# A two-layer recurrent trunk on one core: two output tiles moved behind the chunk loop, a convolution's state load merged into the next block, and squares summed on VectorE

## The chip, the core and the metric

The kernel runs on one core of a Trainium2 chip. The metric is the device time of one execution in microseconds (us), the median of three runs. Everything is float32 unless said otherwise. PE is TensorE's matmul queue, PEld its weight loads, DVE is VectorE, ACT is ScalarE, POOL is GpSimd, SP is SyncE, which here only issues DMAs.

## The reference

One step of a two-layer trunk for 256 prompt tokens and 8 sequences of 8 sample tokens (320 token columns in all, width 2048).

```python
def rmsnorm(x, g): ...            # x / sqrt(mean(x*x over the 2048 features) + 1e-6) * g
for layer in range(2):
    x = x + mixer(rmsnorm(x))     # layer 0: RG-LRU and gated linear attention; layer 1: mLSTM
    x = x + hier_moe(rmsnorm(x))  # 16 experts, two per token
y = rmsnorm(x)

# layer 0's mixer ends in
y = concatenate([ya, yb]) @ w_out          # ya from the RG-LRU, yb from the gated linear attention
# layer 1's mixer begins with
xm, z = split(xn @ w_up); xc, new_buf = causal_conv(xm, conv_buf, conv_w, conv_b); xc = silu(xc)
```

`causal_conv` has four taps, so each of the 8 sequences brings three earlier rows (`conv_buf`, 24 rows of 4096) that add to its first three tokens.

## The kernel before

Activations lie feature-major: 128 features on the partitions, 320 tokens along them, 16 chunks of features. The program is a row of blocks. Inside a block each engine runs its own list of instructions and waits on semaphores; at its end all engines meet, and the next block begins. The blocks that matter are, in order: `gla` (layer 0's attention and output projection), `moe` for layer 0, `conv.begin` and `linear` (the first blocks of `mlstm`), and, at the end, `moe` for layer 1.

**gla.** TensorE walks through 8 chunks of prompt tokens, and sample sequence c rides along with chunk c. A step is: two pairs of outer products for the prompt state (`outer`, L1630), one tile of the output projection (`project_out(2c)`, L1591, 8 matmuls of 128x128 by 320, which the trace lists as 16 instructions), the readouts for the prompt chunk (L1644) and for the sample sequence (L1653), two more pairs of outer products, and another tile, `project_out(2c+1)`. The 16 tiles of the steps multiply `ya`, which is ready early; each goes to PSUM bank 7 and is added to the residual by VectorE (`add_out`, L1724), and the next tile waits for that addition. The outer products alternate between banks 5 and 6 and are taken up by VectorE (L1739 for the prompt, L1747 for the sample sequence). After step 7 VectorE finishes the head norm: it reduces the squares that ScalarE made of the readouts (L1728), takes the root with ScalarE (L1695), inverts it, and scales `o_n` (ScalarE L1698, VectorE L1764). TensorE turns `o_n` (L1666, 20 transposes), VectorE multiplies it into the gate (L1772), and then TensorE runs 16 more tiles with `yb` (t from 16 to 31). SP loads the weights of `w_out` as 16 units of 1 MB, two tiles each, in three buffers; unit u waits until unit u-3 is used up (`out_done`, L1561).

**Norm.** `Norm` is used by both `moe` calls and by the `linear` of `mlstm`. ScalarE squares the 16 chunks of the residual (L225) into two buffers in turn. TensorE multiplies each square with a matrix of ones and accumulates (L232), which sums over the partitions and the chunks at once, and frees the buffer. VectorE scales the sum (L237), ScalarE takes the root (L227), VectorE inverts it (L239) and scales 16 chunks of x (L242).

**moe.** SP's list begins with four small loads and the first 13 of the weight units (two DMAs of 512 KB each). Before unit 13 SP stores the normalised tokens to DRAM (`x_rows`, L556), when ScalarE has copied them out of PSUM (L819), and waits for that and for the first gather. POOL gathers the tokens of an expert pair from `x_rows` (L623) after `source_kept` (routing done, set by VectorE's L981) and `rows_stored`. The expert matmuls start from the gathered tokens.

**mlstm.** `conv.begin` is a block of its own: SP loads the 24 state rows (L372), TensorE turns them in 32 transposes into banks 0 and 1 (L377), VectorE spreads the bias (L383) and adds the state's share (`add_state`, L397 and L400, three rounds). Then comes the block of `linear`: SP loads eight weight slots of 1 MB, the norm runs, and TensorE multiplies (L306), with ScalarE and VectorE convolving behind it. PSUM bank 7 takes the norm's sum; the projection uses all eight banks.

The order of everything above is written out by hand.

Of the kernel before, what the change touches and what calls it, by code (L numbers as in the profile page):

```python
# [102 lines left out]
@contextmanager  # L103
def signal(m, name):

    yield m.signals.take()
    m.signals.held -= 1
# [100 lines left out]
class Norm:  # L208
# [5 lines left out]
    def __init__(self, m, ctx, gain, at, out):  # L214
        self.m, self.gain, self.at, self.out = m, gain, at, out
        self.sq = view(m.arena, 20480, 2, T)
        self.rstd = view(m.arena, 20480 + 2 * T, T)
        self.squared, self.summed, self.root, self.normed = (
            ctx.enter_context(signal(m, name)) for name in ("squared", "summed", "root", "normed"))
# [26 lines left out]
def linear(nc, m, weights, kc, rhs, copy_to=None, conv=None, norm=None):  # L246
# [15 lines left out]
    with ExitStack() as ctx:  # L262
# [8 lines left out]
        norm = Norm(m, ctx, *norm, m.XN) if norm else None  # L271
        block = ctx.enter_context(nc.Block())

        @block.sync
        def _(sp):
# [3 lines left out]

            for s in range(used_slots):  # L280
                load(0, s)
# [55 lines left out]
        def _(dve):  # L337
            if norm:
                norm.vector(dve)
            if copy_to is not None:  # L340
# [22 lines left out]
class Conv:  # L363
# [39 lines left out]
    def begin(self, nc, state, rows, tmp):  # L403

        m = self.m
        with signal(m, "state_in") as state_in, signal(m, "turned") as turned, nc.Block() as block:
            @block.sync
            def _(sp):
                self.load_state(sp, state, rows, state_in)

            @block.tensor
            def _(pe):
                pe.wait_ge(state_in, 16)
                self.turn_state(pe, rows, 0, turned)

            @block.vector
            def _(dve):
                self.spread_bias(dve)
                dve.wait_ge(turned, 1)
                self.add_state(dve, 0, tmp)  # L420
# [36 lines left out]
def moe(nc, m, I, O, layer):  # L457
# [61 lines left out]
    with ExitStack() as ctx:  # L519
# [374 lines left out]
        def _(dve):  # L894
            norm.vector(dve)
            bc = [P, 3, 4]
# [618 lines left out]
def gla(nc, m, I, O, stored):  # L1515
# [34 lines left out]
    with ExitStack() as ctx:  # L1550
# [27 lines left out]
        def _(pe):  # L1578
            def project_out(t):
# [55 lines left out]
            for c in range(NCH):  # L1635
# [4 lines left out]
                project_out(2 * c)  # L1640
# [19 lines left out]
                project_out(2 * c + 1)  # L1660
# [41 lines left out]
        def _(dve):  # L1702
# [17 lines left out]
            def add_out(t):  # L1720
                dve.wait_ge(out_done, t + 1)
                x = m.x[:, t % 16, :]
                bank = 7 if t < 16 else 6 + t % 2
# [6 lines left out]
            for c in range(NCH):  # L1730
# [10 lines left out]
                add_out(2 * c)  # L1741
# [8 lines left out]
                add_out(2 * c + 1)  # L1750
# [449 lines left out]
def mlstm(nc, m, I, O):  # L2200
# [4 lines left out]
    conv.begin(nc, I["state_mlstm_conv"], view(m.arena, 0, DI), view(m.ring, 0, IC, B, 3))  # L2205
    linear(nc, m, I["l1_w_up"][0][:, 0:DI], DC, lambda k: m.XN[:, k, :],
           copy_to=lambda n: xm[:, bass.ds(n, 1), :].squeeze(1), conv=conv, norm=("norm_mix_g", DC))
# [542 lines left out]
```

## Time and profile before

| what | us |
|---|---|
| median of three runs | 3223.09 (3222.06 to 3224.28) |
| the profiled execution | 3223.03 |
| its span, first to last instruction | 3221.2 |
| PE busy | 2865.9 (89%) |
| DVE busy | 989.3 (31%) |
| ACT busy | 507.9 (16%) |
| TensorE's mean granted clock, share of full | 0.937 |

A busy share is a mean over all blocks. The blocks follow each other with a meeting of all engines between, so what a change is worth has to be read inside a block: which work ends last there. The chain of waits of the page covers only the last block here; for the earlier ones the timeline and the idle times in it are read. In a timeline an idle time in square brackets stands before the instruction, with what ended it.

### The profile page before, as it was taken

The numbers are of one execution on the slowest core, as the hardware profiler recorded it, in microseconds if no ns is written. First come the engines' busy times: TensorE is split into PE (matmuls) and PEld (weight loads), VectorE is DVE, ScalarE is ACT, GpSimd is POOL, SyncE is SP. The second block draws the span as 40 slices with busy tenths as digits, with TensorE's granted clock in tenths as the row PEclk, the third lists the DMA queues.
The fourth block names the chain that finished last, engine by engine and source line by source line (L and its number), as shares of the span: only waits on it lengthen the run. The fifth ranks groups of instructions, "written<-read, shape, count | busy, mean of one in ns | idle before, by whom it ended". The sixth has DMA issues, their size and how long they took to land. (4 is left out here: it accounts for less than half of the span.)

```text
span 3221.2 us, 34972 instructions
## 1 busy us (share of the span) xinstructions
PE 2865.9 (89%) x13359; PEld 1627.2 (51%) x13359; DVE 989.3 (31%) x1999; ACT 507.9 (16%) x886; POOL 95.0 (3%) x150
## 2 busy tenths in 40 slices
PE   8999999989995999999978879997997996989993
PEld 5676766533332777666753254454445443543331
DVE  2102133211113222210045564455456453221113
ACT  2002210211112011001021131122113110131111
POOL 0000000000000000000000000000000000000001
PEclk9999999989996999999988779998998998989996
DMA  5333433588995432343419929956993994489996
GB/s 151 107 114 118 134 119 109 191 314 347 359 405 197 132 124 84 101 142 121 127 41 397 418 102 352 407 212 231 402 365 106 396 409 166 159 328 388 347 381 237
DMA packets 297233, 752.24 MB, mean 234 GB/s; under 512 B 45696, under 2 KB 105676, under 8 KB 287412
## 3 DMA queue, kind: packets, MB, share of 16 engines
q1 hardware_dynamic: 282348, 677.48, 57.3%
q0 software_dynamic: 8960, 65.02, 5.1%
q10 hardware_dynamic: 5792, 7.90, 0.7%
q8 instruction: 92, 1.51, 0.2%
q14 instruction: 41, 0.34, 0.0%
HBM read 676.70 MB, written 199.44 MB: 272 GB/s over the span
## 5 line engine op out<-in xcount | busy, mean ns | idle before, releaser
L2667 DVE SCALAR_TENSOR_TENSOR ring<-ring,small,psum 128x512 f32<-128x512 f32 x512 | 355.7, 743 | 406.1 <-PE psum L2609 405.4
L1257 PE MATMUL psum<-x_norm,ring 128*128 128x320 f32 x1280 | 349.2, 435 | 0.0
L1257 PEld LDWEIGHTS psum<-x_norm,ring 128*128 128x128 f32 x1280 | 244.6, 191 | 103.0 <-issue 3.1
L2013 PE MATMUL psum<-x_norm,ring 128*128 128x320 f32 x1024 | 279.0, 435 | 6.3 <-DMA ring<-in_l_w_up 6.3
L306 PE MATMUL psum<-x_norm,ring 128*128 128x320 f32 x1024 | 278.5, 435 | 4.0 <-DVE x_norm L242 4.0
L2013 PEld LDWEIGHTS psum<-x_norm,ring 128*128 128x128 f32 x1024 | 195.3, 191 | 88.7 <-DMA ring<-in_l_w_up 6.8
L306 PEld LDWEIGHTS psum<-x_norm,ring 128*128 128x128 f32 x1024 | 196.0, 191 | 86.6 <-issue 6.4
L2609 PE MATMUL psum<-ring 72*128 72x512 bf16 x512 | 182.7, 406 | 31.2 <-DVE ring L2667 22.2
L701 PE MATMUL psum<-ring,x_norm 128*64 128x512 f32 x896 | 197.6, 596 | 0.0
L2598 PE MATMUL psum<-ring,x_norm 128*32 128x256 f32 x2048 | 172.9, 411 | 27.2 <-DMA ring<-in_state_mlstm_C 26.4
L701 PE MATMUL psum<-arena,x_norm 128*64 128x512 f32 x768 | 171.8, 602 | 3.6 <-DMA arena<-in_moe_w_up 3.6
L2609 PEld LDWEIGHTS psum<-ring 72*128 72x128 bf16 x512 | 38.5, 97 | 182.1 <-DVE ring L2667 110.1
L701 PEld LDWEIGHTS psum<-ring,x_norm 128*64 128x64 f32 x896 | 63.4, 138 | 123.3 <-issue 123.0
L1028 DVE TENSOR_TENSOR arena<-arena,psum 128x256 f32<-128x256 f32 x26 | 10.9, 421 | 366.4 <-ACT arena L862 366.4
L2598 PEld LDWEIGHTS psum<-ring,x_norm 128*32 128x32 f32 x2048 | 41.4, 110 | 138.1 <-issue 95.4
L701 PEld LDWEIGHTS psum<-arena,x_norm 128*64 128x64 f32 x768 | 54.9, 139 | 110.6 <-issue 110.6
L2589 PE MATMUL psum<-arena,spare 128*128 128x320 f32 x384 | 107.3, 432 | 0.0
L2589 PE MATMUL psum<-arena 128*128 128x320 f32 x384 | 107.3, 432 | 0.0
L728 PE MATMUL psum<-arena 128*64 128x512 f32 x448 | 98.6, 592 | 3.8 <-DMA arena<-in_moe_w_down 3.8
L1591 PE MATMUL psum<-arena,x_norm 128*128 128x320 f32 x352 | 100.5, 443 | 0.0
L728 PE MATMUL psum<-ring,arena 128*64 128x512 f32 x384 | 88.5, 615 | 13.3 <-DMA ring<-in_moe_w_down 13.3
L431 DVE TENSOR_SCALAR arena<-arena,params (+1 forms) x40 | 16.7, 416 | 261.9 <-ACT arena L323 178.0
(456 smaller groups left out, 2890.2 us busy)
## 6 DMA issues: line engine op xcount, KB each, us to landing
ring<-in_state_mlstm_C SPq DMA_DIRECT2D x256, 512.0 KB, 7.6
out_s_m_C<-ring SPq DMA_DIRECT2D x256, 512.0 KB, 7.1
ring<-in_l_w_up SPq DMA_DIRECT2D x64, 1024.0 KB
ring<-in_moe_w_gate SPq DMA_DIRECT2D x112, 512.0 KB
ring<-in_moe_w_up SPq DMA_DIRECT2D x112, 512.0 KB
arena<-in_moe_w_down SPq DMA_DIRECT2D x112, 512.0 KB
arena<-in_moe_w_gate SPq DMA_DIRECT2D x96, 512.0 KB
arena<-in_moe_w_up SPq DMA_DIRECT2D x96, 512.0 KB
```

The costliest lines, as they stand in the source:

```text
L306: mm = pe.matmul(m.psum[:, cb * TPB + t, 0:T], slots[:, s, k, t * P:(t + 1) * P], rhs(g * KPS + k), start=(g == 0 and k == 0), stop=(g == ...
L431: dve.tensor_scalar(y[:, 0:T_P], x[:, 0:T_P], w, self.m.prm[:, bass.ds(c + self.b, 1)], ALU.mult, ALU.add)
L701: mm = pe.matmul(m.psum[64 * i:64 * i + 64, 0, :], x_t[:, 4 * s + c, 64 * i:64 * i + 64], w[:, :, c, :], start=(s == 0 and c == 0), stop=( ...
L728: mm = pe.matmul(m.psum[64 * i:64 * i + 64, 4 + n, :], hid_t[:, k, 64 * i:64 * i + 64], w[:, n * 512:(n + 1) * 512], start=(k == 0), stop= ...
L1028: dve.tensor_tensor(hid, act_g, m.psum[:, 0, FE:2 * FE], ALU.mult).then_inc(hid_done, 1)
L1257: mm = pe.matmul(m.psum[:, t, 0:T], slots[:, s, k, t * P:(t + 1) * P], m.XN[:, KPS * s + k, :], start=(s == 0 and k == 0), stop=(s == SLOT ...
L1591: mm = pe.matmul(m.psum[:, bank, 0:T], units[u % 3][:, k, P * (t % 2):P * (t % 2) + P], proj[:, rows + k, :], start=(k == 0), stop=(k == 7))
L2013: mm = pe.matmul(m.psum[:, t, 0:T], slots[:, s, k, t * P:(t + 1) * P], m.XN[:, KPS * s + k, :], start=(s == 0 and k == 0), stop=(s == SLOT ...
L2589: mm = pe.matmul(m.psum[:, 7, 0:T], down[odd][:, k, r * P:(r + 1) * P], xm[:, (h - 1) * HC + k, :], start=(k == 0), stop=(k == HC - 1))
L2598: mm = pe.matmul(m.psum[32 * j:32 * j + 32, 0, 256 * half:256 * half + 256], q_one[odd][:, c, :], c_slot[:, c, j * 256:(j + 1) * 256], sta ...
L2609: pe.matmul(m.psum[:, 5 + e, :], k72[odd][0:ROWS72, c, :], v72[odd][0:ROWS72, 4 * e:4 * e + 4, :], start=True, stop=True).then_inc(outer, 1)
L2667: dve.scalar_tensor_tensor(part_c, part_c, wcol[:, h, bass.ds(b, 1)], m.psum[:, 5 + e, :], ALU.mult, ALU.add).then_inc(updated, 1)
```

## The change

1. In `gla`, tiles 14 and 15 (the two of step 7) are issued behind the chunk loop, ahead of the transposes of `o_n`. Tile 15 goes to bank 5 and waits for the last outer product to be taken up instead of for the addition of tile 14. VectorE's two additions go behind the scaling of `o_n`, ahead of the multiplication into the gate.
2. The block of `conv.begin` goes. Its work becomes part of the block of `linear`: SP issues the state rows ahead of the weight slots; TensorE turns them (banks 4 and 5) ahead of the norm's matmul; VectorE sums the squares, spreads the bias, adds the state's share, and then goes on with the norm. TensorE waits for `state_added` ahead of the projection, and the buffer for the products lies in `spare` instead of `ring`.
3. In `Norm`, VectorE adds the 16 squares one after the other, each addition followed by a drain, into a buffer that takes the first square directly; TensorE multiplies the total once with the ones. ScalarE's square c waits (from c = 3 on) for addition c-2. `vector` is split in two: the additions, and `scale` (the rest).

```diff
 class Norm:
     def scalar(self, act):
         for c in range(DC):
-            if c >= 2:
-                act.wait_ge(self.summed, c - 1)
-            act.activation(self.sq[:, c % 2, :], self.m.x[:, c, :], ACT.Square).then_inc(self.squared, 1)
+            if c >= 3:
+                act.wait_ge(self.added, c - 2)
+            out = self.sq[:, c % 2, :] if c else self.total
+            act.activation(out, self.m.x[:, c, :], ACT.Square).then_inc(self.squared, 1)
     def tensor(self, pe):
-        for c in range(DC):
-            pe.wait_ge(self.squared, c + 1)
-            pe.matmul(self.m.psum[:, 7, 0:T], self.m.ones[:, :], self.sq[:, c % 2, :], start=(c == 0),
-                      stop=(c == DC - 1)).then_inc(self.summed, 1)
+        pe.wait_ge(self.added, DC)
+        pe.matmul(self.m.psum[:, 7, 0:T], self.m.ones[:, :], self.total, start=True, stop=True).then_inc(self.summed, 1)
     def vector(self, dve):
-        dve.wait_ge(self.summed, DC)
+        for c in range(1, DC):
+            dve.wait_ge(self.squared, c + 1)
+            dve.tensor_tensor(self.total, self.total, self.sq[:, c % 2, :], ALU.add).then_inc(self.added, 1)
+            dve.drain()
+        dve.drain().then_inc(self.added, 1)
+
+    def scale(self, dve):
+        dve.wait_ge(self.summed, 1)
...
 def linear(...):                                  # SyncE
+            if conv:
+                conv.load_state(sp, conv.state, conv.rows, conv.state_in)
             for s in range(used_slots):
                 load(0, s)
...                                                # TensorE
+            if conv:
+                pe.wait_ge(conv.state_in, 16)
+                conv.turn_state(pe, conv.rows, conv.bank, conv.turned)
             if norm:
                 norm.tensor(pe)
+            if conv:
+                pe.wait_ge(conv.state_added, 1)
...                                                # VectorE
             if norm:
                 norm.vector(dve)
+            if conv:
+                conv.spread_bias(dve)
+                dve.wait_ge(conv.turned, 1)
+                conv.add_state(dve, conv.bank, conv.tmp)
+                dve.drain().then_inc(conv.state_added, 1)
+            if norm:
+                norm.scale(dve)
...
 def gla(...):                                     # project_out(t), TensorE
                 if t < 16:
-                    if t:
+                    if 0 < t < 15:
                         pe.wait_ge(out_added, t)
-                    bank, rows = 7, GA
+                    if t == 15:
+                        pe.wait_ge(taken, 8 * NCH)
+                    bank, rows = 7 if t < 15 else 5, GA
...                                                # the chunk loop, TensorE
-                project_out(2 * c)
+                if c < NCH - 1:
+                    project_out(2 * c)
...
-                project_out(2 * c + 1)
+                if c < NCH - 1:
+                    project_out(2 * c + 1)
+            project_out(14)
+            project_out(15)
             for k in range(5):
                 pe.wait_ge(scaled_act, k + 1)
...                                                # VectorE: the same two conditions on add_out, and
                                  ALU.mult).then_inc(scaled_dve, 1)
+            add_out(14)
+            add_out(15)
             dve.wait_ge(gated, 1)
...
 def mlstm(...):
-    conv.begin(nc, I["state_mlstm_conv"], view(m.arena, 0, DI), view(m.ring, 0, IC, B, 3))
+    conv_state = (I["state_mlstm_conv"], view(m.arena, 0, DI), view(m.spare, 0, IC, B, 3), 4)
```

## Rows read from the trace of the kernel before

**Rows 1.** Timeline, end of `gla`: start us, duration, engine, line, operation, [idle before].
```profile
514.87 4.57 PE L1591 MATMUL psum<-arena,x_norm 128*128 128x320 f32 x16
519.37 0.64 PE L1644 MATMUL psum<-ring 128*32 128x256 f32 x8
...
521.54 1.73 DVE L1747 SCALAR_TENSOR_TENSOR arena<-arena,small,psum 128x256 f32<-128x256 f32 x4 [1.57 <-PE psum L1630]
522.29 4.57 PE L1591 MATMUL psum<-arena,x_norm 128*128 128x320 f32 x16
...
527.48 1.87 DVE L1728 TENSOR_REDUCE small<-arena 128x2 f32<-128x512 f32 x3
...
531.68 4.50 PE L1666 MATMUL psum<-ident,arena 128*128 128x128 f32 x20 [4.81 <-DVE arena L1764]
533.02 3.95 DVE L1772 TENSOR_TENSOR arena<-arena,psum 128x256 f32<-128x256 f32 x10
537.05 8.88 PE L1591 MATMUL psum<-arena,spare 128*128 128x320 f32 x32 [0.87 <-DVEq L1774]
```

**Rows 2.** Busy time by stretch: us, then PE, PEld, DVE, ACT, POOL, PEclk, DMA share, GB/s.
```profile
531.68:536.20 4.52, 4.50 (x20) 4.10 (x20) 4.24 (x12) 0.80 (x3) 0.00 (x0) 0.50 0.00 0
1046.60:1052.00 5.40, 5.40 (x10) 3.46 (x11) 5.40 (x13) 0.00 (x0) 0.00 (x0) 0.50 1.05 388
2685.80:2687.55 1.75, 0.01 (x1) 0.00 (x0) 1.62 (x4) 0.52 (x2) 0.00 (x0) 1.00 0.00 0
```

**Rows 3.** Timeline, `moe` of layer 0: transposes at full clock.
```profile
635.13 1.97 PE L654 MATMUL psum<-ident,x_norm 128*128 128x128 f32 x16
```

**Rows 4.** Timeline, `conv.begin` and the start of `linear` in `mlstm`.
```profile
1015.43 1.23 DVE L383 COPY arena<-params 128x2048 f32<-128x2048 f32 x1 [1.39 <-PEq L93]
1019.81 3.60 PE L377 MATMUL psum<-ident,arena 24*128 24x24 f32 x32 [6.23 <-DMA arena<-in_state_mlstm_conv]
1023.45 1.31 DVE L397 TENSOR_TENSOR ring<-psum,params 128x128 f32<-128x128 f32 x6 [6.79 <-PE psum L377]
...
1028.23 0.62 DVE L400 TENSOR_TENSOR arena<-arena,ring 128x256 f32<-128x256 f32 x1
...
1029.19 0.83 ACT L225 ACTIVATE arena<-x_resid 128x320 f32<-128x320 f32 x2 [21.08 <-PEq L406]
...
1042.64 0.49 DVE L237 TENSOR_SCALAR arena<-psum 128x320 f32<-128x320 f32 x1 [13.79 <-PE psum L232]
...
1046.59 63.74 PE L306 MATMUL psum<-x_norm,ring 128*128 128x320 f32 x226 [3.99 <-DVE x_norm L242]
```

**Rows 5.** Timeline, `mlstm`: VectorE operations of 128x320 with drains between.
```profile
1673.55 0.49 DVE L2491 TENSOR_TENSOR arena<-arena,ring 128x320 f32<-128x320 f32 x1
1674.12 2.15 DVE L2493 RECIPROCAL arena<-arena 128x320 f32<-128x320 f32 x1
```

**Rows 6.** Timeline, the norms of the two `moe` blocks.
```profile
608.11 0.83 ACT L225 ACTIVATE arena<-x_resid 128x320 f32<-128x320 f32 x2 [75.64 <-PEq L93]
...
620.77 0.49 DVE L237 TENSOR_SCALAR arena<-psum 128x320 f32<-128x320 f32 x1 [14.02 <-PE psum L232]
...
2788.51 0.83 ACT L225 ACTIVATE arena<-x_resid 128x320 f32<-128x320 f32 x2 [80.90 <-PEq L262]
...
2799.97 0.49 DVE L237 TENSOR_SCALAR arena<-psum 128x320 f32<-128x320 f32 x1 [11.76 <-PE psum L232]
```

**Rows 7.** Timeline, the first gather of each `moe`; then line L981 by itself.
```profile
657.35 1.13 POOL L623 DMA_INDIRECT x_norm<-x_rows,small  x1 [48.97 <-DMA x_rows<-arena]
...
2838.86 1.02 POOL L623 DMA_INDIRECT x_norm<-x_rows,small  x1 [50.09 <-DMA x_rows<-arena]
...
L981 DVE CAST small<-psum x2: 172/172/172, 655.5 to 2835.2; 128x13 int32<-128x13 f32 x2
```

**Rows 8.** Busy time by stretch, `moe` of layer 0: columns as in rows 2.
```profile
616.00:654.00 38.00, 26.48 (x132) 14.68 (x131) 18.79 (x65) 15.99 (x23) 0.00 (x0) 0.85 1.02 411
...
655.60:656.00 0.40, 0.00 (x0) 0.00 (x0) 0.33 (x3) 0.00 (x0) 0.00 (x0) 0.50 0.05 20
```

More of the change, by code:

```diff
@@ L216, in __init__ @@
         self.sq = view(m.arena, 20480, 2, T)
-        self.rstd = view(m.arena, 20480 + 2 * T, T)
-        self.squared, self.summed, self.root, self.normed = (
-            ctx.enter_context(signal(m, name)) for name in ("squared", "summed", "root", "normed"))
+        self.rstd = self.total = view(m.arena, 20480 + 2 * T, T)
+        self.squared, self.added, self.summed, self.root, self.normed = (
+            ctx.enter_context(signal(m, name)) for name in ("squared", "added", "summed", "root", "normed"))
     def scalar(self, act):
         for c in range(DC):
-            if c >= 2:
-                act.wait_ge(self.summed, c - 1)
-            act.activation(self.sq[:, c % 2, :], self.m.x[:, c, :], ACT.Square).then_inc(self.squared, 1)
+            if c >= 3:
+                act.wait_ge(self.added, c - 2)
+            out = self.sq[:, c % 2, :] if c else self.total
+            act.activation(out, self.m.x[:, c, :], ACT.Square).then_inc(self.squared, 1)
         act.wait_ge(self.root, 1)
@@ L243, in vector, with linear @@
                                      self.rstd, ALU.mult, ALU.mult).then_inc(self.normed, 1)
-def linear(nc, m, weights, kc, rhs, copy_to=None, conv=None, norm=None):
+def linear(nc, m, weights, kc, rhs, copy_to=None, conv=None, conv_state=None, norm=None):
     kg = kc // KPS
@@ L271, in linear @@
         norm = Norm(m, ctx, *norm, m.XN) if norm else None
+        if conv:
+            conv.prepare(m, ctx, *conv_state)
         block = ctx.enter_context(nc.Block())
@@ L339, in _ @@
                 norm.vector(dve)
+            if conv:
+                conv.spread_bias(dve)
[4 more added lines that the diff above has]
+                norm.scale(dve)
             if copy_to is not None:
@@ L401, in add_state, with prepare @@
             dve.drain()
[L403 to L420, printed above, removed]
+    def prepare(self, m, ctx, state, rows, tmp, bank):
+        self.state, self.rows, self.tmp, self.bank = state, rows, tmp, bank
+        self.state_in, self.turned, self.state_added = (ctx.enter_context(signal(m, n)) for n in (
+            "state_in", "state_turned", "state_added"))
     def convolve(self, dve, first, count):
@@ L895, in _ @@
             norm.vector(dve)
+            norm.scale(dve)
             bc = [P, 3, 4]
@@ L1722, in add_out @@
                 x = m.x[:, t % 16, :]
-                bank = 7 if t < 16 else 6 + t % 2
+                bank = (7 if t < 15 else 5) if t < 16 else 6 + t % 2
                 dve.tensor_tensor(x, x, m.psum[:, bank, 0:T], ALU.add).then_inc(out_added, 1)
@@ L1740, in _ @@
                                                      ALU.add).then_inc(taken, 1)
-                add_out(2 * c)
+                if c < NCH - 1:
+                    add_out(2 * c)
                 b = c
@@ L1749, in _ @@
                                                  ALU.add).then_inc(taken, 1)
-                add_out(2 * c + 1)
+                if c < NCH - 1:
+                    add_out(2 * c + 1)
                 dve.drain()
@@ L2204, in mlstm @@
     conv = Conv(m, xm, xc, IC, "l1_conv_w", "l1_conv_b", IC // (2 * TPB), True, leave=1)
-    conv.begin(nc, I["state_mlstm_conv"], view(m.arena, 0, DI), view(m.ring, 0, IC, B, 3))
+    conv_state = (I["state_mlstm_conv"], view(m.arena, 0, DI), view(m.spare, 0, IC, B, 3), 4)
     linear(nc, m, I["l1_w_up"][0][:, 0:DI], DC, lambda k: m.XN[:, k, :],
-           copy_to=lambda n: xm[:, bass.ds(n, 1), :].squeeze(1), conv=conv, norm=("norm_mix_g", DC))
+           copy_to=lambda n: xm[:, bass.ds(n, 1), :].squeeze(1), conv=conv, conv_state=conv_state, norm=("norm_mix_g", DC))
     wq, wk, wv = (view(m.small, IC * QB * i, IC, QB) for i in range(3))
```

## The prediction

> **What bounds the kernel now.** The page's busy shares come first: TensorE is busy 89% of the span, so where it stands idle is where there is time to win. They are means over blocks, so the timeline of the blocks that the change touches comes next, read for idle times of TensorE and for what ended them. There are three kinds of place. At the end of `gla` TensorE stands for 4.81 us, from the end of tile 15 to the first transpose, then turns `o_n` in 4.50, then stands 0.87 more, while VectorE and ScalarE finish the head norm one after the other [rows 1]. At the start of `mlstm` it does nothing that the next layer needs for 31 us: block start at 1015.43, first projection matmul at 1046.59, with the state's preparation and then the norm in series [rows 4]. In each `moe` a norm, whose sum alone takes about 12 us, runs ahead of the routing [rows 6]; but there the first gather, which starts the expert work, ended its wait on the store of `x_rows`, not on the routing [rows 7], and the DMA engines were full at 411 GB/s ahead of it [rows 8]. So two of the three places are bound by the chain that the change shortens, and the third by transfers.
>
> **Part 1, the moved tiles.** Tile 14 took 519.37 - 514.87 = 4.50 us; the readouts and outer products between the two tiles 522.29 - 519.37 = 2.92; tile 15 again 4.5, to 526.87 [rows 1]. Without the tiles the 2.92 us start at 514.87 and end at 517.79, and the two tiles then fill 517.79 to 526.8: TensorE's work up to there only changes its order. VectorE's last take-up (L1747) was at 521.54; it moves up by 4.50 to 517.04 and ends at 518.77. In before the reductions then had to wait for the addition of tile 15 and began at 527.48, and the first transpose followed 4.20 later, at 531.68 [rows 1]. In after they begin at about 518.9, so `o_n` is ready to turn from 523.1 on, and its other four pieces follow while TensorE still multiplies. The 4.81 us of idle time go entirely. The wait of tile 15 for the last take-up (518.77) comes 3.5 us before that tile starts; if it were late, the 20 transposes behind it would be too.
>
> The transposes start at 526.87. In before they ran at half clock, 4.50 us for 20 [rows 2]; without the idle time ahead of them the clock should hold, and by 16 in 1.97 at full clock [rows 3] they take 2.5. VectorE is late next: two additions of 0.49 (the second cannot start before tile 15 ends: 526.9 to 527.4), and then ten multiplications into the gate, 3.95 us [rows 1], the first of them when four transposes are done (527.5). They end at 531.5, and the first `yb` tile starts 0.08 later, at 531.6 instead of 537.05. **Gain 5.45 us.** Bounds: with the transposes at half clock the last of them ends at 531.4 and the last pair of multiplications at 532.4, a gain of 4.6; with the additions free, 5.9. SP's queue: the two state stores and the prompt state's store issue 4.5 us earlier; unit 10 waits for tile 15, which ends at the same time as before, and its weights are needed at t = 20, four tiles (17 us) after 531.6. Nothing there moves the end.
>
> **Part 2, the merged state load.** Before: block start 1015.43; the state rows land and are turned by 1023.41 (1019.81 + 3.60); `add_state` runs from 1023.45 to 1028.85 (5.40); the next block begins at 1029.19 with the squares; their sum is ready at 1042.64; and 3.95 us of scaling, root and inversion lead to the first projection matmul at 1046.59 [rows 4]. After, all on one VectorE list from 1015.43: two squares 0.83 and a hand-off 0.04 (as from 1023.41 to 1023.45), 15 additions, the bias 1.23 + 0.08, `add_state` 5.40 + 0.1, and the 3.95. The matmul of the total, the transposes and the landing lie beside this, and so does the one table load for the root, since ScalarE is free once it has squared.
>
> An addition of two 128x320 operands with a drain behind it does not stand in this place, but in `mlstm`: from one start to the next 1674.12 - 1673.55 = 0.57 [rows 5]. 15 of them are 8.55. Bounds: 0.49 each (the drain free) gives 7.35; 0.65 (a late square each time) 9.75. I take 0.57, the row of the same operation and drain. ScalarE's square, 0.42 in a pair [rows 4], is shorter, and two buffers let it run one ahead.
>
> Sum: 1015.43 + 0.87 + 8.55 + 1.31 + 5.50 + 3.95 = 1035.6, against 1046.59: **gain 11.0 us**, between 9.8 and 12.2. The state must be turned by 1026.2, where `add_state` starts. With the landing as before it is at 1023.4, a margin of 2.8 us. Its DMA is now followed by eight weight slots on the same queue. In these rows no load runs beside it; I take the old landing, since it is issued first, and the late landing is a rival. The slots are issued 13.8 us earlier, the matmul 11.0, so they have more time than before.
>
> The clock: in before the first projection matmuls ran at half clock for 5.40 us, some ten matmuls [rows 2], which cost 2.7. TensorE is idle longer ahead of them in after, but it can't run below half, so I take the same loss; none at all would be 2.7 more gain, and half as long again 1.35 less. The Trainium skill, "TensorE: Matmul & The Clock Gate", section "Part 1: The HAM clock gate", says that the array gets half of its clock pulses after it has been idle, which speaks against taking 16 matmuls out of a norm to the benefit of another engine. By that rule the loss would be new; by the row it is paid already.
>
> **Part 3, squares summed on VectorE, in the two `moe`.** Sum phase before: 620.77 - 608.11 = 12.66 and 2799.97 - 2788.51 = 11.46 [rows 6]. After: 0.83 + 0.04 + 8.55 + one matmul, about 1.3 (two instructions of 0.54 at half clock [rows 2] and hand-offs, an estimate) = 10.7. So the norms end 2.0 and 0.8 us earlier. But the gather waits for `x_rows`, and that store stands on SP's queue behind 13 weight units (13.6 MB) that were issued at the block's start, whatever the norm does; with its own 2.6 MB they fill 411 GB/s for 39.5 us, which is the stretch that rows 8 shows full. `source_kept` came at 655.5 and 2835.2, the gathers at 657.35 and 2838.86 [rows 7]. **Gain 0**, at most 2.0 + 0.8 if the routing did decide, and a loss only if the norm grew by over 1.7 and 3.5 us. Weights past the 13th unit wait for the gather, so nothing else starts earlier.
>
> **Sum.** 5.45 + 11.0 + 0 = 16.45. Every block starts when the one before ends, so what a block gains the end gains. The profiled execution took 3223.03, 0.06 below the median: 3223.03 - 16.45 = 3206.6, for the median too.
>
> **Rivals.** (a) *The clock falls in the new gap of `gla`.* Between the last transpose (529.4) and 531.6 TensorE stands 2.2 us. If the clock falls there, the first `yb` tiles lose as the projection did, 2.7 us: 3209.3. Against it: 1.75 us of idle time later in the trace left it at 1.00 [rows 2]; for it: 4.81 did not. 13%.
>
> (b) *The routing decides the gathers after all*, and the 2.8 us count: 3203.8. For it: in layer 0 only 1.7 us lie between `source_kept` and the gather, and the DMA engines were nearly empty from 655.6 [rows 8]. 10%.
>
> (c) *The state rows land behind the weights.* At 388 GB/s [rows 2] eight slots and the rows take 22.6 us, so they land near 1039, and the projection starts 13.1 later (transposes, `add_state`, scaling), 5.5 after the old time: the whole gain of part 1 is gone, 3223.1. Equal to before from a landing at 1039; no gain in this part from 1033.5. Against it: the rows are issued first. The Trainium skill, "DMA: Bandwidth & Descriptors", section "Queues, rings and completion order", says that on each DMA engine descriptors are consumed in ring order, which speaks against this rival too; no run here shows both loads together. 4%.
>
> (d) *Squares and additions don't overlap, and the kernel gets slower.* The place is the loop of two buffers in all three norms. Serial, a chunk costs 0.42 + 0.57 and two hand-offs of 0.08 (as from 536.97 to 537.05 [rows 1]): 1.15. Then `mlstm` gains 11.0 - 15 x 0.58 = 2.3, the sum phases are 19.4 instead of 12.66 and 11.46, and past the margins of 1.7 and 3.5 the gathers lose 5.1 and 4.5: 3223.03 - 5.45 - 2.3 + 9.6 = 3224.9. It decides from about 1.11 a chunk; 0.2% slower needs 1.25. Against it: two buffers, and a square shorter than an addition. 4%.
>
> **How the numbers follow.** The forecast, 3206.6 with its own range of 3204 to 3209, gets 69%; (a) 13, (b) 10, (c) 4, (d) 4. About 0.2% (6.4 us) is what a measurement of this kernel can tell from no change. Faster by more than that: forecast, (a) and (b), 92%. Within: (c) and most of (d), 6%. Slower by more: 2%. Range 3202.5 to 3211: from (b) with the additions at 0.49 to (a) with them at 0.65.
>
> **What would show it.** In the trace of after: the transposes L1666 follow tile 15 without a gap and take about 2.5 us, and `yb` starts some 4.8 us after tile 15 instead of 10.2. In `mlstm` the first projection matmul comes about 20.2 us after the block's start, `add_state` starts with no wait, additions are 0.57 apart. In `moe` L237 comes 10.7 us after the first square, and the gather comes as long after it as before (49.2 and 50.4 us). The prediction is wrong if the gathers move with the norm, if additions are over 0.65 apart, if VectorE waits for the turned state, or if the half clock shows at the first `yb` tiles.

## The result, and the profile after

| | before | after |
|---|---|---|
| median of three runs, us | 3223.09 (3222.06 to 3224.28) | 3200.45 (3200.4 to 3203.6) |
| the profiled execution, us | 3223.03 | 3203.6 |
| its span, us | 3221.2 | 3201.8 |
| TensorE's mean granted clock | 0.937 | 0.934 |

The ratio is 0.9929, with an interval of 0.9914 to 0.9943: 22.6 us less. The forecast was 3206.6 with a range of 3202.5 to 3211: direction and mechanism held, and the time lies 2.05 us below the low end.

Line numbers moved: `project_out` is L1602 now, the transposes L1681, the multiplications L1791, `add_out` L1739, the reductions L1743, the squares L226, the additions L237, the scaling of the sum L243, the state's transposes L399, `spread_bias` L405, `add_state` L419 and L422, the projection L321, the gather L631 and `source_kept`'s conversion L990.

The end of `gla` in the timeline of after (start us, duration, engine, line, operation, idle time before and what ended it):

```profile
518.11 8.88 PE L1602 MATMUL psum<-arena,x_norm 128*128 128x320 f32 x32
519.18 1.87 DVE L1743 TENSOR_REDUCE small<-arena 128x2 f32<-128x512 f32 x3
...
526.83 2.35 PE L1681 MATMUL psum<-ident,arena 128*128 128x128 f32 x20
527.03 0.49 DVE L1739 TENSOR_TENSOR x_resid<-x_resid,psum 128x320 f32<-128x320 f32 x1 [2.02 <-PE psum L1602]
527.54 3.40 DVE L1791 TENSOR_TENSOR arena<-arena,psum 128x256 f32<-128x256 f32 x10
531.03 8.88 PE L1602 MATMUL psum<-arena,spare 128*128 128x320 f32 x32 [1.85 <-DVEq L1793]
```

Tiles 14 and 15 stand together at 518.11, and the head norm (L1743 and what follows) runs beside them instead of after them. The transposes follow without an idle time, where before had 4.81 [rows 1], and the `yb` tiles start at 531.03 instead of 537.05.

Busy time by stretch of after (us, then PE, PEld, DVE, ACT, POOL, granted clock, DMA share, GB/s): the transposes, the gap behind them, the first `yb` tile, a stretch ahead of layer 0's gather, and the start of the projection:

```profile
526.83:529.20 2.37, 2.35 (x21) 2.10 (x19) 2.15 (x6) 0.00 (x0) 0.00 (x0) 1.00 0.35 73
529.20:531.03 1.83, 0.00 (x1) 0.01 (x1) 1.74 (x6) 0.00 (x0) 0.00 (x0) 1.00 1.05 374
531.03:535.00 3.97, 3.97 (x15) 2.86 (x16) 0.00 (x0) 0.00 (x0) 0.00 (x0) 1.00 0.14 48
610.00:648.00 38.00, 25.02 (x124) 14.20 (x125) 20.23 (x68) 14.00 (x19) 0.00 (x0) 0.72 1.03 412
1028.60:1031.00 2.40, 2.40 (x5) 1.62 (x6) 2.40 (x6) 0.00 (x0) 0.00 (x0) 0.50 1.06 389
1031.00:1035.00 4.00, 4.00 (x14) 2.78 (x13) 4.00 (x10) 0.00 (x0) 0.00 (x0) 0.84 0.57 209
```

The transposes ran at full clock, against 0.50 before [rows 2], and the new gap of 1.83 us left the clock at 1.00.

The start of `mlstm` in the timeline of after, where one block does what two did:

```profile
1008.03 0.38 SPq L394 DMA_DIRECT2D arena<-in_state_mlstm_conv  x1
1008.92 8.67 DVE L237 TENSOR_TENSOR arena<-arena 128x320 f32<-128x320 f32 x15 [2.23 <-ACT arena L226]
1012.74 3.60 PE L399 MATMUL psum<-ident,arena 24*128 24x24 f32 x32 [6.51 <-DMA arena<-in_state_mlstm_conv]
1017.78 1.23 DVE L405 COPY arena<-params 128x2048 f32<-128x2048 f32 x1 [0.18 <-issue]
1019.08 1.32 DVE L419 TENSOR_TENSOR spare<-psum,params 128x128 f32<-128x128 f32 x6
...
1024.65 0.49 DVE L243 TENSOR_SCALAR arena<-psum 128x320 f32<-128x320 f32 x1 [0.17 <-issue]
1028.60 62.63 PE L321 MATMUL psum<-x_norm,ring 128*128 128x320 f32 x225 [9.43 <-DVE x_norm L248]
```

From 1008.92 on VectorE works almost without a pause: additions, bias, state, scaling; its longest wait, 0.54 us, is for ScalarE's root. The state is turned at 1016.34, 2.7 us before VectorE asks for it. The first projection matmul comes 20.57 us after the block's start, against 31.16 [rows 4].

The sums and the gathers of the two `moe` blocks in the timeline of after:

```profile
602.09 1.19 ACT L226 ACTIVATE arena<-x_resid 128x320 f32<-128x320 f32 x3 [78.10 <-PEq L93]
613.25 0.49 DVE L243 TENSOR_SCALAR arena<-psum 128x320 f32<-128x320 f32 x1 [1.62 <-PE psum L232]
651.55 1.13 POOL L631 DMA_INDIRECT x_norm<-x_rows,small  x1 [49.20 <-DMA x_rows<-arena]
...
2768.69 1.19 ACT L226 ACTIVATE arena<-x_resid 128x320 f32<-128x320 f32 x3 [80.89 <-PEq L268]
2779.85 0.49 DVE L243 TENSOR_SCALAR arena<-psum 128x320 f32<-128x320 f32 x1 [1.63 <-PE psum L232]
2820.19 1.01 POOL L631 DMA_INDIRECT x_norm<-x_rows,small  x1 [51.24 <-DMA x_rows<-arena]
```

The conversion that ends in `source_kept`, by its line (times of one in ns, first and last us):

```profile
L990 DVE CAST small<-psum x2: 174/174/174, 648.7 to 2813.4; 128x13 int32<-128x13 f32 x2
```

The sums take 11.16 us in both, against 12.66 and 11.46 [rows 6], but the gathers come 49.5 and 51.5 us after the first square, against 49.2 and 50.4 [rows 7]. The conversion now stands 2.9 and 6.8 us ahead of them (1.9 and 3.7 in before [rows 7]), and the store of `x_rows` still ends their wait.

Where the 19.4 us between the two profiled executions went, stretch by stretch:

| stretch | before | after | gain |
|---|---|---|---|
| start to first square of layer 0's `moe` | 608.11 | 602.09 | 6.02 |
| from there to its first gather | 49.24 | 49.46 | -0.22 |
| to the start of `mlstm` | 358.08 | 356.48 | 1.60 |
| to the first projection matmul | 31.16 | 20.57 | 10.59 |
| to ScalarE's first copy of a projection tile | 37.19 | 36.35 | 0.84 |
| to layer 1's `moe` | 1704.73 | 1703.74 | 0.99 |
| to its first gather | 50.35 | 51.50 | -1.15 |
| to the end of the span | 382.3 | 381.6 | 0.7 |

The change touches the first and fourth stretch and the two ahead of the gathers. All others run the same instructions in both, 4.1 us of the sum; the fifth of them, 0.84, starts behind a longer idle time and is looked at below.

### The profile page after: what moved, and what is told of

It reads as the page before. It is cut to its first block and busy times, and to the rows that moved or that the text cites. A ratio compares the mean times of both kernels' runs of the same rounds, so it can differ in the third digit from the quotient of the medians.

```text
span 3201.8 us, 34875 instructions
## 1 busy us (share of the span) xinstructions
PE 2831.1 (88%) x13269; PEld 1610.1 (50%) x13269; DVE 1011.4 (32%) x2044; ACT 507.0 (16%) x886; POOL 94.8 (3%) x150
## 5 line engine op out<-in xcount | busy, mean ns | idle before, releaser
L321 PE MATMUL psum<-x_norm,ring 128*128 128x320 f32 x1024 | 277.7, 435 | 9.4 <-DVE x_norm L248 9.4
L321 PEld LDWEIGHTS psum<-x_norm,ring 128*128 128x128 f32 x1024 | 195.7, 191 | 91.8 <-issue 11.5
L1602 PE MATMUL psum<-arena,x_norm 128*128 128x320 f32 x352 | 100.7, 444 | 0.0
L439 DVE TENSOR_SCALAR arena<-arena,params (+1 forms) x40 | 16.7, 417 | 259.1 <-ACT arena L338 176.6
```

Of the source, the lines that this page charges most:

```text
L321: mm = pe.matmul(m.psum[:, cb * TPB + t, 0:T], slots[:, s, k, t * P:(t + 1) * P], rhs(g * KPS + k), start=(g == 0 and k == 0), stop=(g == ...
L439: dve.tensor_scalar(y[:, 0:T_P], x[:, 0:T_P], w, self.m.prm[:, bass.ds(c + self.b, 1)], ALU.mult, ALU.add)
L1602: mm = pe.matmul(m.psum[:, bank, 0:T], units[u % 3][:, k, P * (t % 2):P * (t % 2) + P], proj[:, rows + k, :], start=(k == 0), stop=(k == 7))
```

## The experiments

Each of three groups of runs was timed beside before, each group on another chip: e1 to e4 against a median of 3225.34 (27 runs of before), e5 to e8 against 3225.35 (11), e9 to e12 against 3221.77 (9). Ratios are to these. A gain that stands beside a ratio is worked out from it.

### The changed kernel again: e4, e11

No edit.

> The changed kernel itself once more, against the kernel before, to see how much of the difference repeats. The first measurement gave 22.6 us at the median of three runs, while the profiled execution of the changed kernel was 19.4 us below the profiled one of before. Theory S (sizes and scatter): the three parts give about 6.0 (output tiles) + 10.6 (state load) + 0.9 (half clock at the first projection matmuls) = 17.5 us, and the rest is scatter between executions; then the median difference lands between 17 and 20.5 us. Theory D (something behind the edits runs faster in every execution): 21.5 to 23.5 us again.

> The changed kernel a third time. In five more executions it stood at 3209.69 against 3225.34 of before, ratio 0.9949 (0.9932 to 0.9966), where three executions had given 0.9929. Theory S says that the worth of the edits is about 17 us (ratio 0.9947) and single executions scatter by several us around it: ratio between 0.993 and 0.996, a spread of over 8 us between its executions, with the stage of the mLSTM heads (first projection matmul to the last moe block) differing by several us between profiled executions of this same program. Theory D: ratio 0.993 or lower again.

e4: median 3209.69 us (3200.05 to 3213.88, 5 runs), ratio 0.9949 (0.9932 to 0.9966), 16.4 us. e11: 3206.45 (3203.15 to 3211.46, 5), 0.9953 (0.9940 to 0.9967), 15.1 us. Both repeats come out near 15 to 16 us, with intervals that reach from 11 to 22, so the 22.6 us of the first three runs are most likely more than the change is worth. The unchanged kernel before ran from 3216.79 to 3233.54 in these 47 executions, and after from 3200.05 to 3213.88 in 13.

### The tiles alone: e1

Before, with the `gla` part of the change only:

```diff
-                project_out(2 * c)
+                if c < NCH - 1:
+                    project_out(2 * c)
...
+            project_out(14)
+            project_out(15)
```

> Part 1 alone: the two output tiles behind the chunk loop, all else as before. Theory S: 6.0 us below before, with the next block starting at about 602.1 instead of 608.1. Theory D: more than 8 us below before, with the blocks after gla shorter too. The forecast's own figure was 5.45.

3217.1 us (11 runs), ratio 0.9977 (0.9966 to 0.9988): 7.4 us, with 3.9 to 11 in the interval. In its trace the `moe` block starts at 602.3, 5.8 earlier than in before, with the transposes at 2.35 us, the multiplications at 3.40 and `yb` 4.2 behind the start of the transposes as in after. The part gains the same alone as together.

### The merged state load alone: e2

Before, with one block instead of two; TensorE sums the squares as in before, behind the transposes:

```diff
+            if conv:
+                pe.wait_ge(conv.state_in, 16)
+                conv.turn_state(pe, conv.rows, conv.bank, conv.turned)
             if norm:
                 norm.tensor(pe)
+            if conv:
+                pe.wait_ge(conv.state_added, 1)
```

> Part 2 alone: the state load merged into the block of linear, with the squares still summed by TensorE, behind its 32 transposes. The sum then starts when the state is turned, some 8.3 us after the block's start, and runs about 11 to 12 us: sum ready 20 us after the start, first projection matmul 24 us after it instead of 31.2. Theory S: 7 us below before. Theory D: more than 9.

3216.45 us (9 runs), ratio 0.9970 (0.9960 to 0.9981): 9.7 us. That is more than its stage shows, and why is open. Timeline of e2:

```profile
1012.55 0.38 SPq L386 DMA_DIRECT2D arena<-in_state_mlstm_conv  x1
1017.20 3.60 PE L391 MATMUL psum<-ident,arena 24*128 24x24 f32 x32 [6.45 <-DMA arena<-in_state_mlstm_conv]
1020.74 13.25 PE L232 MATMUL psum<-arena,ones 128*128 128x320 f32 x32
1034.03 0.49 DVE L237 TENSOR_SCALAR arena<-psum 128x320 f32<-128x320 f32 x1 [7.75 <-PE psum L232]
1037.98 2.47 PE L315 MATMUL psum<-x_norm,ring 128*128 128x320 f32 x4 [3.99 <-DVE x_norm L242]
```

The projection comes 25.4 us after the block's start: 5.7 us gained, not 10.6. TensorE's own list is the bound here: transposes, which wait for the landing, and then 13.25 us of squares. VectorE idles 7.75 at its end.

### VectorE's squares alone: e3

Before, with the new `Norm` in all three places:

```diff
-        for c in range(DC):
-            pe.wait_ge(self.squared, c + 1)
-            pe.matmul(self.m.psum[:, 7, 0:T], self.m.ones[:, :], self.sq[:, c % 2, :], start=(c == 0),
...
+            dve.tensor_tensor(self.total, self.total, self.sq[:, c % 2, :], ALU.add).then_inc(self.added, 1)
+            dve.drain()
```

> Part 3 alone: squares summed by VectorE in all three norms, the state prepared in its own block as before. Theory S: the sum phase of mlstm goes from 13.45 to 11.2 us (first square to L237), gain 2.3 us there; in the two moe blocks the sum phases go from 12.66 and 11.46 to 11.2, but the gathers still come 49.3 and 50.4 to 51.5 us after the block's start, gain 0. Total 2.3 us below before. Rival (the routing decides the gathers): 4 us below before, with the gathers 1.5 and 0.3 us earlier in their blocks. Theory D: 5 us or more.

3223.01 us (12 runs), ratio 0.9989 (0.9978 to 1.0001): not told from before. From the first square to the first projection matmul it takes 15.1 us instead of 17.4 [rows 4]. The gathers of e3:

```profile
659.48 1.13 POOL L630 DMA_INDIRECT x_norm<-x_rows,small  x1 [48.90 <-DMA x_rows<-arena]
...
2840.30 1.01 POOL L630 DMA_INDIRECT x_norm<-x_rows,small  x1 [50.88 <-DMA x_rows<-arena]
```

They come 49.2 and 51.2 us after the first squares (610.32 and 2789.15). The sum takes 11.15 us instead of 12.66 in layer 0 (and no less than before in layer 1: 11.53), and the conversion that ends in `source_kept` comes 1.3 and 1.1 us earlier; the gathers come no earlier for it. Added up, e2 and e3 give 5.7 + 2.3 = 8.0 us at this place, and together 10.6: with the additions on VectorE the norm need not stand behind the transposes, so the landing of the state is covered as well.

### Later norms in `moe`: e7

After, with four copies on VectorE, each with a drain, ahead of `scale` in both `moe`:

```diff
+            for _ in range(4):
+                dve.tensor_copy(norm.sq[:, 0, :], norm.sq[:, 1, :])
+                dve.drain()
             norm.scale(dve)
```

> The changed kernel with four more VectorE copies of 128x320 (with drains, about 2.2 us) ahead of the scaling in the two moe norms; the copies only overwrite a buffer that is free by then. If the store of x_rows decides the first gathers, the scaling moves 2.2 us later and the gathers stay 49.3 and 50.4 to 51.5 us after their block's start (margins 2.7 and 6.6 us): same time as the changed kernel, within 1 us. If the routing decides, the gathers move by 2.2 us each and the kernel loses 4.4 us.

Timeline of e7, the copies and the first gather:

```profile
611.82 1.53 DVE L905 COPY arena<-arena 128x320 f32<-128x320 f32 x4 [0.18 <-issue]
613.43 0.49 DVE L243 TENSOR_SCALAR arena<-psum 128x320 f32<-128x320 f32 x1
...
651.45 1.13 POOL L631 DMA_INDIRECT x_norm<-x_rows,small  x1 [49.08 <-DMA x_rows<-arena]
```

The gathers come 49.3 and 50.9 us after the first square (602.11 and 2771.96), about as in after. But this run does not test what it was meant to. The copies took 1.53 us in all and lay in the 1.62 in which VectorE waits for TensorE's matmul in after anyhow, so the scaling (L243) came 11.32 and 11.34 us after the first square instead of 11.16: the norm is hardly longer. Time: 3205.54 (6 runs), ratio 0.9945 (0.9929 to 0.9961). Rival (b) is settled by e5 and e9 below.

### The store on another queue: e5, e12, and with TensorE's squares, e6

After, with the three stores of `x_rows` issued by ScalarE behind its copies instead of by SP behind 13 weight units:

```diff
-                    for j, (t0, n) in enumerate(TILES):
-                        sp.wait_ge(tok_kept, 4 * j + 4)
-                        sp.dma_start(m.x_rows[t0:t0 + n, :], x_tok[0:n, j, :]).then_inc(rows_stored, 16)
...
+                if g == 3:
+                    t0 = TILES[j][0]
+                    act.wait_ge(tok_kept, i + 1)
+                    act.dma_start(m.x_rows[t0:t0 + n, :], x_tok[0:n, j, :]).then_inc(rows_stored, 16)
```

> The changed kernel with the three stores of x_rows issued on ScalarE's queue instead of SP's, where they stood behind the first 13 weight units. If that queue position decides the gathers, the store no longer waits for all the weights: layer 0's gather comes about 1.2 us after source_kept (648.9 - 602.1 = 46.8 us after the block's start), so 48 instead of 49.5, and layer 1's at 46 instead of 51.5; the gathers themselves then share the DMA engines with the last weights, so the gain is 1.5 to 5 us against the changed kernel. If the DMA engines' total is the limit and the order does not matter, no change.

> The changed kernel with the stores of x_rows on ScalarE's queue, once more, beside the changed kernel on the same chip. In its profile the transposes of the first gathered tokens came 53.9 and 55.1 us after the block's start instead of 55.8 and 57.9. Expected 4.8 us below the changed kernel, ratio to before 0.991 to 0.994.

Timeline of e5, both gathers:

```profile
649.58 1.13 POOL L628 DMA_INDIRECT x_norm<-x_rows,small  x1 [47.42 <-DVE small L991]
...
2817.90 1.01 POOL L628 DMA_INDIRECT x_norm<-x_rows,small  x1 [46.15 <-DVE small L991]
```

What ends the wait has changed from the store to the routing (L991), and the gathers come 47.7 and 46.4 us after the first square (601.90 and 2771.48), 1.8 and 5.1 earlier than in after. That shows the store's place in SP's queue as the bound of after. The time: 3199.99 us (6 runs), ratio 0.9925 (0.9909 to 0.9940), and e12 3203.49 (5 runs), 0.9938 (0.9925 to 0.9952), against 0.9945 for e7 (after but for the hidden copies) and 0.9953 for e11 on the same chips. The intervals overlap, so the gain in time is not shown; both pairs point the same way.

e6 adds to e5 the norm of before in `moe`, summed by TensorE.

```diff
-        norm = Norm(m, ctx, "norm_ffn_g", layer * DC, xn)
+        norm = PeNorm(m, ctx, "norm_ffn_g", layer * DC, xn)
```

> As the run before, but the two moe norms sum their squares with TensorE again, as in the kernel before. If the routing is the limit once the store is out of the queue, the sum phases are 12.7 and 11.5 us instead of 11.2 and the kernel is 1.5 to 2 us slower than the run before. If the store still decides, no difference.

Gathers 47.7 and 47.6 us after the first square: 0 and 1.1 later than in e5. 3202.51 (6 runs), ratio 0.9935 (0.9919 to 0.9951). Where the routing decides, VectorE's sum is worth at most that 1.1; the total can't tell it.

### The state rows behind the weights: e8

After, with rival (c) made true; one execution:

```diff
-            if conv:
-                conv.load_state(sp, conv.state, conv.rows, conv.state_in)
             for s in range(used_slots):
                 load(0, s)
+            if conv:
+                conv.load_state(sp, conv.state, conv.rows, conv.state_in)
```

> The changed kernel with the state rows issued behind the eight weight slots. The forecast's rival (c) with its price: the rows land about 22.6 us after the block's start plus 1, the transposes L399 start near 24 us instead of 4.7, add_state waits for them, and the first projection matmul comes near 37 us after the block's start instead of 20.5: 16 us slower than the changed kernel. If the rows overtook the weights, 20.5 and no loss.

Timeline of e8, whose block starts at 1010.68:

```profile
1023.32 2.65 SPq L394 DMA_DIRECT2D arena<-in_state_mlstm_conv  x1
1037.74 3.60 PE L399 MATMUL psum<-ident,arena 24*128 24x24 f32 x32 [28.86 <-DMA arena<-in_state_mlstm_conv]
1041.38 1.32 DVE L419 TENSOR_TENSOR spare<-psum,params 128x128 f32<-128x128 f32 x6 [19.71 <-PE psum L399]
1050.91 4.41 PE L321 MATMUL psum<-x_norm,ring 128*128 128x320 f32 x9 [8.20 <-DVE x_norm L248]
```

VectorE stands 19.71 us for the state, and the projection comes 40.2 us after the start instead of 20.6. Part of that is SP's own list: it issued the rows 12.6 us after the start, behind the eight loads, and they were there another 14.4 later. 3227.2 us in one execution, against 3225.35 for before: the mechanism of (c) exists, and is dearer than I put it (19.6 at this place instead of 16). In after the rows were turned from 4.7 us after the start, eight slots behind them or not.

### Squares and additions made serial: e9

After, with rival (d) made true in all three norms; one execution:

```diff
-            if c >= 3:
-                act.wait_ge(self.added, c - 2)
+            if c >= 2:
+                act.wait_ge(self.added, c - 1)
```

> The changed kernel with ScalarE's square c waiting for addition c-1 instead of c-2, so that squares and additions cannot overlap: the price of the forecast's rival (d). Forecast there: 1.15 us a chunk instead of 0.57, the first projection matmul 8.7 us later in its block (29 us after the start), the two moe gathers later by their sum phases (about 19.4 us) less their margins (2.7 and 6.6 us): 5.5 and 1.5 us. Together 15 to 16 us slower than the changed kernel, so close to the kernel before.

Timeline of e9, two additions of layer 0's `moe` and the gathers:

```profile
605.41 0.49 DVE L237 TENSOR_TENSOR arena<-arena 128x320 f32<-128x320 f32 x1 [2.22 <-ACT arena L226]
606.44 0.49 DVE L237 TENSOR_TENSOR arena<-arena 128x320 f32<-128x320 f32 x1 [0.54 <-ACT arena L226]
...
657.80 1.13 POOL L631 DMA_INDIRECT x_norm<-x_rows,small  x1 [52.98 <-DVE small L990]
...
2835.61 1.01 POOL L631 DMA_INDIRECT x_norm<-x_rows,small  x1 [51.22 <-DVE small L990]
```

The conversions of e9, by their line:

```profile
L990 DVE CAST small<-psum x2: 173/173/173, 657.3 to 2835.2; 128x13 int32<-128x13 f32 x2
```

The additions are 1.03 apart, not 1.15, and now the routing ends the wait of both gathers (53.3 and 51.5 us after the first squares at 604.55 and 2784.12): the margin is used up, as rival (d) has it. This also shows what the margin is. Counted from the first square, the conversions come 6.2 and 6.3 us later than in after; layer 0's gather moves by 3.8, and layer 1's, where the margin was 6.8, not at all. So in after the routing did not decide the gathers, and rival (b) falls. The projection starts 26.8 us after the block's start instead of 20.6. 3218.19 us, against 3221.77 for before: in this one execution the change, wholly serial but below the 1.11 from which (d) decides, is no loss.

### TensorE's squares around the transposes: e10

e5, and in `mlstm` TensorE sums the squares with the state's transposes after the sixth, so that VectorE has only bias, state and scaling:

```diff
+            def turn():
+                pe.wait_ge(conv.state_in, 16)
+                conv.turn_state(pe, conv.rows, conv.bank, conv.turned)
...
-                norm.tensor(pe)
+                norm.tensor(pe, turn if conv else None)
```

> The run before with one more edit: in the block of linear TensorE sums the squares again (16 matmuls with the ones) and turns the state between the sixth and the seventh of them, so that VectorE's list there is only bias, state and scaling. If VectorE's list of additions plus state is what set the first projection matmul (20.5 us after the block's start), the two now run side by side: sum ready about 15 us after the start, first projection matmul near 19 us, 1.5 us sooner and the kernel 1.5 us faster than the run before. If landing or turning of the state decides, no gain.

Timeline of e10, whose block starts at 1006.09:

```profile
1006.64 5.25 PE L278 MATMUL psum<-arena,ones 128*128 128x320 f32 x12 [2.35 <-ACT arena L269]
1011.82 2.17 PE L438 MATMUL psum<-ident,arena 24*128 24x24 f32 x32
1013.92 6.81 PE L278 MATMUL psum<-arena,ones 128*128 128x320 f32 x20
...
1024.72 5.60 PE L362 MATMUL psum<-x_norm,ring 128*128 128x320 f32 x10 [3.99 <-DVE x_norm L288]
```

Busy time by stretch, the same four microseconds of the projection (2.4 to 6.4 behind its first matmul) in e10 and then in e12:

```profile
1027.12:1031.12 4.00, 4.00 (x11) 2.59 (x10) 4.00 (x10) 0.00 (x0) 0.00 (x0) 0.63 1.02 375
```

```profile
1028.52:1032.52 4.00, 4.00 (x10) 2.60 (x9) 4.00 (x10) 0.00 (x0) 0.00 (x0) 0.58 0.61 223
```

The projection starts 18.6 us after the start, 1.9 sooner than in after, so VectorE's list was the bound. The clock is at 0.63 in these four microseconds, where it was at 0.84 in after, and the first copy comes 37.2 us behind the first matmul instead of 36.4. That is not shown to come from the edit: e12, without it, has 0.58 and 37.4. 3202.12 us (5 runs), ratio 0.9941 (0.9927 to 0.9954), not told from e12 (0.9938).

## Why the prediction was right or wrong

**Part 1 held, a little too small.** The 4.81 us of idle time went, the transposes ran at full clock, and VectorE was late next, all as forecast. The gain is 6.0 (5.8 in e1) instead of 5.45. The term that was off is the ten multiplications: 3.40 us instead of 3.95. I took the row of before [rows 1] at its length. One of them takes 0.41 us in either trace; but a row of the timeline runs from the first start to the last end, and in before only 3.65 of the 3.95 are busy, where in after all 3.40 are. That fits short waits for transposes at half clock, two of which (0.45) take longer than a multiplication's step of 0.34 in after; e1 has the 3.40 as well. The transposes themselves were forecast at 2.5 and took 2.35. Rival (a) fell: the gap of 1.83 us left the clock at 1.00.

**Part 2 held.** 10.6 instead of 11.0: the additions are 0.58 apart (8.67 for 15, 0.1 more than forecast), and pauses of 0.18 and 0.17 ahead of the bias and of the scaling make most of the rest. The landing was as in before, as taken. The half-clock loss was put down as unchanged. From first matmul to first copy the stretch was 0.84 us shorter in the profiled execution of after. The rows of before and after behind that number, in the timelines:

```profile
1083.78 1.41 ACT L323 COPY arena<-psum 128x320 f32 x4
```

```profile
1064.95 1.41 ACT L338 COPY arena<-psum 128x320 f32 x4
```

That number is not shown to be the change's. In the profiles of after, e4, e11, e5, e12, e6 and e7, which all share this stage, the stretch takes 35.9 to 37.4 us, and e5 and e12, one and the same program, have 36.0 and 37.4; before, e1, e2 and e3 have 37.2 to 37.6. It is shorter on average, but with one profile of each these runs cannot tell whether the change did it. TensorE idled 9.43 us ahead of the projection instead of 3.99 [rows 4], and its clock was at 0.50 behind either. The rule of the Trainium skill that I weighed there ("TensorE: Matmul & The Clock Gate", "Part 1: The HAM clock gate"), half of the clock pulses after idling, agrees with that 0.50, and as forecast it was no new cost.

**Part 3 held.** The gain is 0. The sum phases came out at 11.16 instead of 10.7 (the wait for the matmul is 1.62 instead of the 1.3 that I estimated, the additions 0.1 longer), and it does not matter: in e3 the routing came earlier and in layer 1 of e9 6.3 us later, and the gathers stayed where they were; moving the store (e5, e12) moved them. That layer 1's gather comes 51.5 us after the first square and not 50.4 is no loss by the change either: e1 and e2, whose `moe` is that of before, have 51.1. The ring order that I cited from the Trainium skill against rival (c) ("DMA: Bandwidth & Descriptors", "Queues, rings and completion order") agrees with e8: issued behind eight slots the rows were there 27.1 us after the start, ahead of them 4.7.

**What failed is the step from the sum to the range.** The stretches that the forecast had terms for gave 6.0 + 10.6 + 0 = 16.6 against my 16.45; that the sum fits so well is partly luck, since one term was 0.6 too small and the other 0.4 too large. A right sum would have said 3206.4, inside the range and 6.0 above the result. Of these 6.0 us, 2.8 are all other differences between the two profiled executions (the later gathers counted in), and 3.2 lie between the profiled execution of after (3203.6) and the median of its three. The step that failed is "for the median too": I set the difference of two profiled executions equal to that of two medians of three, and gave the range no scatter. I took three executions of before within 2.2 us, said that 0.2% (6.4 us) is what a measurement can tell, and built the range from rivals and row bounds alone. But executions of before spread over 16.7 us, and of after over 13.8. The first measurement drew two executions of after near 3200.4, among the lowest of 13, and e4 and e11 have medians 9 and 6 us above it. The range should have had the scatter of the metric beside the bounds of the terms. Its cause shows in part, below.

**Spells of lower clock are part of the scatter, where it could be seen.** Each execution comes with its mean granted clock: of the 27 of before beside e1 to e4, the three at 0.939 took 3220.1 us on average and the five at 0.934 took 3229.8. The chip may have a part too: before spread over 14.9 and 14.2 us on the first two chips and over 5.5 (9 runs) on the third. Between the first copy of the projection and the last `moe`, which no edit touches, the three profiled executions of after took 1700.3 (e4), 1703.4 (e11) and 1703.7 us, and e5 1710.1. Up to 600 us into that stretch they agree within 0.4; then differences of 1.6 to 1.9 appear at single places, which do not add up to all of it. Busy time of two such places, the same instructions in each kernel. e4:

```profile
1915.27:1926.90 11.63, 11.30 (x54) 5.36 (x54) 4.52 (x8) 1.48 (x3) 0.00 (x0) 1.00 0.92 313
1951.77:1962.12 10.35, 9.99 (x63) 5.67 (x63) 4.13 (x7) 2.02 (x2) 0.61 (x1) 1.00 1.03 416
```

After:

```profile
1916.10:1929.43 13.33, 13.00 (x55) 5.94 (x55) 4.53 (x8) 1.47 (x3) 0.00 (x0) 0.87 0.86 287
```

e5:

```profile
1950.87:1962.85 11.98, 11.60 (x63) 6.38 (x63) 4.13 (x7) 2.02 (x2) 0.61 (x1) 0.86 1.01 409
```

The first stretch begins 7.4 us behind an idle time of 15 us at the start of a head. In e4 the clock was at 1.00 all through it. In after it had stood at 0.92 in the 3.8 us ahead, fell to 0.55 in the first 2.7 us of the stretch and then came back to 1.00: 0.87 on average, and 1.70 us more. The second took 10.35 at 1.00 and 11.98 at 0.86. Why the clock falls or comes back at one execution and not at the next stays open, and the executions of after above 3209 have no profile.

## What to carry to other kernels

Before the sum, name per stage the wait that ends last: taking an idle time out of a chain gave back what its rows said (6.0 and 10.6 us), and shortening a norm ahead of a queued store gave nothing; with the store on another queue it was worth at most 1.1 us. A row's duration is a term only if the engine in it was not paced by another: 3.95 us of multiplications were 3.40 once their transposes came faster. A delay that is put in as a test has to be looked up in the trace: four copies lengthened a norm by 0.2 us, because they fell into a wait. And a range needs the scatter of the metric in it, which three executions do not show; here it was as large as the change.

## What the runs showed of the hardware that was not expected

- Executions of one program on one core spread over 16.7 us of 3225 on three chips, and the time goes with the granted clock; single spells of lower clock cost 1.6 to 1.7 us each where they were seen.
- A longer idle time of TensorE ahead of the projection (9.43 instead of 3.99 us) did not lengthen the half clock behind it: the stretch to the first copy took 35.9 to 37.4 us behind the longer, 37.2 to 37.6 behind the shorter. The same program had 36.0 in one execution and 37.4 in another (e5, e12).
- The mean granted clock over a span is no measure of speed between kernels: in e3 it is 0.929 and in before 0.937, at 3223.2 and 3223.0 us. With the sums on VectorE TensorE stands idle in the norms, and idle stretches count in the mean: 0.73 from 612 to 650 in e3 and 0.72 from 610 to 648 in after, 0.85 in the like stretch of before [rows 8].
